# A smaller limit on the weight bytes in flight over the last 24 MB of a streamed decoder layer, and four 1 MB loads cut in halves

## What was changed

Every load carries its own column offset and width. The four pieces ahead of the last chunk's (160 to 163) are loaded as eight halves of 0.5 MB; the first half uses the semaphore of its place, the second one of four new semaphores. TensorE waits for both halves before it starts on the piece. The limit on the bytes in flight, counted with the load that is to be issued, is no longer 8 MB for all: it is 4 MB for the eight 2 MB loads of pieces 144 to 159, 3 MB for the halves and for the first two pieces of the last chunk, and 2.5 MB for the six pieces behind them.

```diff
-SINGLES = 4
-Load = namedtuple("Load", "first count")
+HALVED = 4
+Load = namedtuple("Load", "first count at cols")
 
 def loads_of(stream):
     loads, i = [], 0
-    near_end = len(stream) - sum(p.kind == "e" for p in stream) - SINGLES
+    end = len(stream) - sum(p.kind == "e" for p in stream)
     while i < len(stream):
-        count = 1 if i >= near_end else 2
-        loads.append(Load(i, count))
-        i += count
+        if i < end - HALVED:
+            loads.append(Load(i, 2, 0, 2 * PIECE_COLS))
+            i += 2
+        elif i < end:
+            for part in range(2):
+                loads.append(Load(i, 1, part * PIECE_COLS // 2, PIECE_COLS // 2))
+            i += 1
+        else:
+            loads.append(Load(i, 1, 0, stream[i].cols))
+            i += 1
     return loads
...
-    IN_FLIGHT = 8 * PIECE_COLS
+    def in_flight(n):
+
+        load = LOADS[n]
+        piece = STREAM[load.first]
+        if piece.kind == "e":
+            return (12 * BANK, 10 * BANK, 10 * BANK)[piece.chunk]
+        if load.first >= FIRST_HALVED:
+            return 12 * BANK
+        return 8 * PIECE_COLS if load.first < FIRST_HALVED - 16 else 4 * PIECE_COLS
...
     def landed_before(n):
 
-        return min(m for m in range(-1, n) if AT[n + 1] - AT[m + 1] <= IN_FLIGHT)
+        return min(m for m in range(-1, n) if AT[n + 1] - AT[m + 1] <= in_flight(n))
...
+        def landing(n):
+
+            if LOADS[n].at:
+                return second_half_in[LOADS[n].first - FIRST_HALVED], FULL
+            place, count = ARRIVED[n]
+            return raw_in[place], count
...
                 if landed_before(n) >= 0:
-                    place, count = ARRIVED[landed_before(n)]
-                    sp.wait_ge(raw_in[place], count)
-                at = load.first % RAW * PIECE_COLS
-                sp.dma_start(ring[:, at:at + AT[n + 1] - AT[n]], source(n)).then_inc(raw_in[load.first % RAW], 16)
+                    landed, count = landing(landed_before(n))
+                    sp.wait_ge(landed, count)
+                at = load.first % RAW * PIECE_COLS + load.at
+                sp.dma_start(ring[:, at:at + load.cols], source(n)).then_inc(landing(n)[0], FULL)
...
-                if i == LOADS[LOAD_OF[i]].first:
-                    place, count = ARRIVED[LOAD_OF[i]]
-                    pe.wait_ge(raw_in[place], count)
+                for n, load in enumerate(LOADS):
+                    if load.first == i:
+                        landed, count = landing(n)
+                        pe.wait_ge(landed, count)
```

More of the change, by code:

```diff
@@ L97, in trunk_rows @@
     LOADS = loads_of(STREAM)
-    LOAD_OF = [n for n, load in enumerate(LOADS) for _ in range(load.count)]
+    FULL, HALVES = 16, HALVED
+    FIRST_HALVED = len(STREAM) - sum(p.kind == "e" for p in STREAM) - HALVES
     ARRIVED = {}
@@ L102, in trunk_rows @@
     for n, load in enumerate(LOADS):
-        uses[load.first % RAW] += 16
-        ARRIVED[n] = (load.first % RAW, uses[load.first % RAW])
-    IN_FLIGHT = 8 * PIECE_COLS
+        if load.at == 0:
+            uses[load.first % RAW] += FULL
+            ARRIVED[n] = (load.first % RAW, uses[load.first % RAW])
+    def in_flight(n):
[6 more added lines that the diff above has]
+        return 8 * PIECE_COLS if load.first < FIRST_HALVED - 16 else 4 * PIECE_COLS
     FIRST = (Segment(0, 0, BANK), Segment(1, BANK, BANK))
@@ L124, in trunk_rows @@
     for load in LOADS:
-        AT.append(AT[-1] + sum(STREAM[load.first + b].cols for b in range(load.count)))
+        AT.append(AT[-1] + load.cols)
     def landed_before(n):
-        return min(m for m in range(-1, n) if AT[n + 1] - AT[m + 1] <= IN_FLIGHT)
+        return min(m for m in range(-1, n) if AT[n + 1] - AT[m + 1] <= in_flight(n))
     def source(n):
@@ L202, in trunk_rows @@
         raw_in = [sem(f"raw_in{s}") for s in range(RAW)]
+        second_half_in = [sem(f"second_half_in{k}") for k in range(HALVES)]
         head_in = sem("head_in")
```

## What the kernel has to compute

```python
D_MODEL, SEQ, D_FF = 2048, 512, 5632

def swiglu_ffn(x, w_gate_up, w_down):
    g, u = jnp.split(x @ w_gate_up, 2, axis=-1)
    return (jax.nn.silu(g) * u) @ w_down

y = swa_sink_attention(x, a_w_in[j], a_sinks[j], a_w_out[j])
x = layer_norm(DEEPNORM_ALPHA * x + y, ln_g[i, 0], ln_b[i, 0])
x = layer_norm(DEEPNORM_ALPHA * x + swiglu_ffn(x, ffn_w_gate_up[i], ffn_w_down[i]), ln_g[i, 1], ln_b[i, 1])
```

## Where the time went without the edit

| | before |
|---|---|
| time, median of 3 runs | 533.22 us (533.05 to 533.71) |
| span of the profiled execution, slowest core (core 5) | 533.2 us |
| spans of the 8 cores in it | 530.6 to 533.2 us |
| PE busy | 401.0 us, 75% of the span |
| transfer engines, mean rate over the span | 335 GB/s, 178.66 MB |
| chain that ended last | DMA 96%, PE 2%, DVE 1% |

### Profiler output for the unedited kernel

One profiled execution on the slowest core, in us unless ns is written; L12 is line 12 of the kernel. 1 busy time (PEld: TensorE's weight loads), 2 busy tenths in 40 slices (PEclk: granted clock), 3 DMA queues, 4 the chain that ended last, 5 costly groups with the idle time before them and its releaser, 6 DMA issues.

```text
span 533.2 us, 4188 instructions; the slowest of 8 cores (530.6 to 533.2 us)
## 1 busy us (share of the span) xinstructions
PE 401.0 (75%) x1824; PEld 148.1 (28%) x1824; DVE 35.9 (7%) x115; ACT 32.2 (6%) x81; POOL 23.8 (4%) x42
## 2 busy tenths in 40 slices
PE   5799989995787675767667777667766775767686
PEld 1343434532222331322212223213212222222231
DVE  2001232304000000000000000000000000000003
ACT  0000222210010000000000000000000000000010
POOL 6820000000000000000000000000000000000000
PEclk9999989998988999898988888888899989898987
DMA  8999999999999999999999999999999999999993
GB/s 240 342 338 347 342 344 342 340 345 340 343 344 340 345 345 344 345 344 342 348 345 345 339 348 344 347 343 339 348 340 349 344 344 344 340 347 347 337 332 119
DMA packets 13993, 178.66 MB, mean 335 GB/s; under 512 B 1556, under 2 KB 1812, under 8 KB 3096
## 3 DMA queue, kind: packets, MB, share of 16 engines
q1 hardware_dynamic: 13824, 178.32, 97.1%
q10 hardware_dynamic: 152, 0.08, 0.1%
HBM read 177.87 MB, written 0.52 MB: 335 GB/s over the span
## 4 chain that ended last, share of the span: by engine, by line
DMA 96%; PE 2%; DVE 1%; SPq 1%; issue 0%; DVEq 0%
DMA raw<-in_w_rows 96%; PE ps L605 1%; PE ps L617 1%; SPq L283 0%; DVE y_row L551 0%; DVE y_row L538 0%; PE ps L705 0%; DVEq L135 0%; SPq L271 0%; SPq L270 0%; DVE stats L483 0%; DVE meanvar L486 0%; SPq L281 0%; DVE stats L472 0%; DVE rstd L492 0%
## 5 line engine op out<-in xcount | busy, mean ns | idle before, releaser
L595 PE MATMUL ps<-raw,x1t 128*64 128x512 f32 x704 | 186.6, 678 | 80.7 <-DMA raw<-in_w_rows 79.9
L595 PEld LDWEIGHTS ps<-raw,x1t 128*64 128x64 f32 x704 | 55.0, 153 | 203.8 <-issue 114.2
L605 PE MATMUL ps<-raw,hm 128*64 128x384 f32 (+2 forms) x480 | 81.0, 482 | 29.5 <-DMA raw<-in_w_rows 29.5
L605 PEld LDWEIGHTS ps<-raw,hm 128*64 128x64 f32 x480 | 34.1, 143 | 81.9 <-issue 65.6
L605 PE MATMUL ps<-raw,o_cols 128*64 128x512 f32 x128 | 30.0, 599 | 2.5 <-DMA raw<-in_w_rows 2.5
L595 PE MATMUL ps<-raw,head 128*64 128x512 f32 x128 | 30.8, 623 | 0.0
L516 DVE TENSOR_TENSOR hm<-sg,ps 128x256 f32<-128x256 f32 x11 | 4.6, 421 | 371.7 <-ACT sg L379 371.7
L372 ACT ACTIVATE gu_rows<-ps 128x512 f32<-128x512 f32 x11 | 6.6, 597 | 323.4 <-PE ps L595 323.4
L580 PE MATMUL ps<-raw 128*128 128x512 f32 x32 | 17.5, 697 | 6.4 <-DMA raw<-in_w_rows 6.4
L312 POOL TENSOR_SCALAR bias<-head 64x192 f32<-64x192 f32 x32 | 21.9, 684 | 6.2 <-DMA head<-in_head 3.6
L605 PEld LDWEIGHTS ps<-raw,o_cols 128*64 128x64 f32 x128 | 8.9, 136 | 18.7 <-issue 15.5
(11 more groups left out here) (77 smaller groups left out, 106.8 us busy)
## 6 DMA issues: line engine op xcount, KB each, us to landing
raw<-in_w_rows SPq DMA_DIRECT2D x80, 2048.0 KB, 24.4
raw<-in_w_rows SPq DMA_DIRECT2D x4, 1024.0 KB, 22.6
raw<-in_w_rows SPq DMA_DIRECT2D x4, 512.0 KB, 21.6
raw<-in_w_rows SPq DMA_DIRECT2D x2, 768.0 KB, 21.5
raw<-in_x_halo SPq DMA_DIRECT2D x1, 1024.0 KB, 9.1
head<-in_head SPq DMA_DIRECT2D x1, 632.0 KB, 5.5
raw<-in_w_rows SPq DMA_DIRECT2D x2, 256.0 KB, 21.3
out_rows<-y_row SPq DMA_DIRECT2D x1, 256.0 KB, 2.1
```

What stands on the lines that cost most here:

```text
L595: step = nc.tensor.matmul(ps[half(h), bank, :], lhs(piece.part, b), slot[:, columns(2 * b + h)], start=first, stop=last)
L605: step = nc.tensor.matmul(ps[half(h), bank, 0:width], lhs, slot[:, cols], start=first, stop=last)
```

## Measured

The kernel needs nearly the same time, 0.33% more.

The changed kernel takes 535.06 us (median of 8 runs, 534.40 to 536.64) against 533.53 us for the kernel before (8 runs, 533.05 to 534.11). The ratio is 1.0033, with a 95% interval of 1.0025 to 1.0042: slower by a third of a per cent. The medians lie 1.5 us apart, and the ratio stands for 1.8 us.

The account below looks back on a forecast made before the run. The prediction took the kernel as bound by its weight stream throughout: 533.2 us, less 1.0 for evener engine ends, plus 0.1 for issues and smaller rows, gave 532.3 us, 8 times in 10 between 530.9 and 533.9 us.

Parts of the forecast that it names:

- a window of 2.5 MB is still 7.6 us of stream: End of weight stream: at 344 GB/s the window touches engine leads of 4 to 6 us only in part; gain about 1 us.
- The prediction's way to a slower kernel: Last 70 us: with two 2 MB loads in flight, engines run dry, losing 2 us, to 535.2 us; slower given 0.13.
- what the leader leaves free may go to the lagging one: End of stream: holding loads back lets lagging engines take the leaders' share; a third to a half of 2.5 us, about 1 us.
- the worth of perfect evenness: Core 5's end: last weights near 525.2 us less mean engine end near 522.7 us, 2.5 us; about 1.2 us on core 0.
- Two readings below these 2.5 us: Stream end: last weights at 525.2 us on core 5, last wait's end at 522.8 us on core 0; few engines lagging.
- one or two engines lagging: Core 5, 520 to 526 us: falling engine shares of 0.88, 0.41 and 0.07 read as one or two late engines.
- The small terms: Added issues, 0.33 us each on an otherwise idle queue, and smaller rows on 4 MB, perhaps 0.1 us; 0.1 us added.

Follow-up runs that it names:

- kernels without a stall: Full change with 4 MB for halves: 0.9996; that with single 1 MB loads: 1.0001; full change, piece 161 at 4 MB: 0.9998; halves alone, 8 MB everywhere: 1.0003.

## Looking back

### Why the prediction was wrong

The prediction was 532.3 us, between 530.9 and 533.9 us, and faster; the kernel took 535.06 us, slower than before by 0.33%, about 1.8 us.

**What made it slower.** The limit of 3 MB on the four pieces 160 to 163 meets loads of 2 MB. The first load of piece 161 must wait for the last 2 MB load to land on all 16 transfer engines, and behind that load only 1 MB, 3 us of stream, is queued. The leading engines, 2.8 us ahead on core 0, run dry before the new load reaches them: core 0 fell to 121 GB/s and core 7 to 82 GB/s between 500 and 502 us, where before no core was below 315 GB/s. With this one piece's limit raised to 4 MB and all the rest of the change kept, the kernel takes 0.9998 of the time of before (0.9989 to 1.0007); with this 3 MB limit alone put into the kernel before, it takes 1.0041 (1.0028 to 1.0053). So this one issue is the whole of the loss, as far as the intervals tell (0.1% each way).

**The step "a window of 2.5 MB is still 7.6 us of stream"**, by which the queue would stay deeper than the engines' lead of 4 to 6 us, is where the prediction failed on this side. It took a limit in bytes for the depth of the queue. But the limit includes the load to be issued, and it is kept by waiting for whole loads; what stands behind the awaited load is less, and least where the loads change size: 1 MB under a limit of 3 MB. The prediction's way to a slower kernel named two 2 MB loads in flight as the danger and priced it at 535.2 us. That the number is near the measured one is luck, for this was the wrong place: under the 4 MB limit core 0 moved 342 GB/s from 480 to 490 us, the mean of the cores was 346 there (348 before), and the kernels that keep this limit and have no stall lose nothing.

**The step "what the leader leaves free may go to the lagging one"** failed as well, and it carried the forecast gain of 1 us: it measured nothing, 0.9998. The evening was real: the landings of the last load on the 16 engines of a core lie 4.9 us apart before (mean over the cores), and 1.2 us in the changed kernel. Without the stall, with piece 161's limit at 4 MB, they lie 1.8 us apart, and the time is that of before. From the landing of the last 2 MB load to that of the last weights took 24.3 us before and 24.8 us there, mean over the cores, for the same 8 MB; the median engine was done 21.6 us after that landing before and 23.6 us there. Counted so, the median engine ends 2 us later, and the last one no earlier; the other kernels without a stall took 24.4 to 25.2 us to the last weights, so 0.5 us between single traces means nothing. That the laggards had already lived off what the leaders left is argued, not shown; it fits core 5 of before, where the rate over the share is 320 / 0.98 = 327 GB/s at 518 to 520 us, 310 / 0.88 = 352 GB/s at 520 to 522 us and 159 / 0.41 = 388 GB/s at 522 to 524 us. If it is so, the 2.5 us that I took for the worth of perfect evenness counted it twice.

Two readings below these 2.5 us were also off, though they didn't decide the outcome. The last load of core 5 landed at 525.8 us, not at 525.2 us, which is the load ahead of it, and that of core 0 at 524.0 us; 522.8 us is where its last wait ended, with two loads still to land. And it was not "one or two engines lagging": on core 5 the 16 engines ended that load all along from 520.7 to 525.8 us, with only two of them behind 524.0 us.

**The small terms held within the noise.** The added issues and the smaller rows were put at 0.1 us; with the halves alone and 8 MB in flight everywhere the kernel took 1.0003 of the time of before (0.9995 to 1.0012), which is 0.6 us at most. Rows of 4 KB moved at 20 to 22 GB/s for each engine there, near the 21 to 22 of the 8 KB rows before.

**Why so little work lost costs so much time.** Between 500 and 504 us the pair of cores 0 and 1 moved (121 + 244 + 338 + 418) / 2 = 560 GB/s together, against 674 before: 0.5 MB less in 4 us, 0.7 us of the pair's stream. From 504 to 510 us it moved 583 against 683 GB/s, 0.6 MB less, 0.9 us. The first part is the stall itself. And it isn't shared evenly: in all four pairs the core whose last 2 MB load landed later is the one that fell (cores 0, 2, 5, 7; core 0 at 499.6 us, core 1 at 498.3 us), as its neighbour already had new loads queued and took the rate, 418 GB/s on core 1. The metric is the slowest core, so the distance of 2.35 us within a pair, 0.9 to 1.3 us in the kernels without a stall, comes on top of the mean. How much is mean and how much unevenness can be read from the spans over all runs of the two further kernels that stall: against before on the same chip the mean core became 1.1 us longer and the slowest 2.1 us with the 3 MB limit put alone into the kernel before, and 1.3 and 2.0 us with the whole change but single loads of 1 MB. That two cores draw on one rate is what the Trainium skill has in "HBM Reference", section "Specifications (TRN2)": the two cores of a domain share its bandwidth. The trace agrees, with 674 GB/s for cores 0 and 1 before and one core's gain at the other's cost after.

What stays open is the second part. From 504 to 510 us the engines of both cores are busy with a share of 0.94 to 1.10, yet the packets move at 16.7 to 19.3 GB/s for each engine, mean over all cores, where before it was 21.0 to 22.2. In the two further kernels with a stall, both with rows of 8 KB, it is 18.1 and 16.3 GB/s for each engine at the lowest, and in none of the four without a stall do the rows of the four pieces move at under 20 GB/s there, so it follows the stall and not the size of the rows. What makes them slow was not tried.

### What to carry to other kernels

A limit on bytes in flight that is kept by waiting for whole loads leaves behind the awaited load only the limit, less the load to be issued, less whatever of the next whole load does not fit; list this number for every issue, above all where the load size changes. By the account above it has to cover the distance between the first and the last transfer engine plus the time until a new load flows, by estimate some 4.0 to 4.5 us here (2.3 to 2.8 us and 1.7 us). Two points were measured behind a load of 2 MB: 1 MB (3 us) was too little and 2 MB (6 us) was enough; nothing between them was tried there. Behind the loads of 768 KB of the last chunk 1.5 MB cost nothing. And a ragged end of the 16 engines is not in itself lost time: closing it from 4.9 to 1.8 us gave nothing, 0.9998 of the time (0.9989 to 1.0007).

### What the runs showed of the hardware that was not expected

- At the end of a stream of 2 MB loads the 16 engines of a core land the last of them 2.3 to 6.3 us apart with 8 MB in flight (means over the cores of 4.1 to 5.3 us in three kernels) and 2.0 to 3.3 us apart with 4 MB in flight (means of 2.3 to 2.7 us in five), with no effect on the time.
- When one core of a pair starves, its neighbour rises at once (core 1 moved 418 GB/s from 502 to 504 us against 315 before), and the core that starved stays behind to the end: 3.1 us between cores 0 and 1, though core 0 moved 388 GB/s from 522 to 524 us, when its neighbour was almost done and moved 47 GB/s.
- After a stall of 2 us, both cores of a pair moved 82 to 106 GB/s less together for 6 us more than in the kernel before, with their transfer engines busy (shares of 0.98 to 1.02 over these 6 us).
